# The adaLN modulation of a hybrid layer: silu(c) times w_ada in column groups of TensorE, norms on VectorE, modulation on VectorE and ScalarE

**Trace summary.** The page is one execution under the profiler, slowest core; times in us unless marked ns, Lnnn a source line. Parts: engine busy times, 40 slices in busy tenths (PEclk is TensorE's granted clock), DMA queues, the critical chain, the costliest instruction groups (busy, mean ns, idle before and its releaser), DMA issues. The chain is left out here.

```text
span 678.5 us, 8563 instructions; the slowest of 8 cores (671.2 to 678.5 us)
## 1 busy us (share of the span) xinstructions
PE 525.6 (77%) x3194; PEld 455.1 (67%) x3194; DVE 463.0 (68%) x796; ACT 200.4 (30%) x419; POOL 267.2 (39%) x336
## 2 busy tenths in 40 slices
PE   5824789999999996898688486769785587659975
PEld 3624689999999875565366475668774577659832
DVE  0597932945844465866876639897779878986746
ACT  4300465233332233563143122433232311001120
POOL 0192445653550100001892399411398137822100
PEclk9855799999999998897878588677997669779979
DMA  8992021426226563010000200000000000002430
GB/s 246 338 332 66 20 94 63 113 83 192 88 78 175 165 202 108 24 46 1 0 1 0 71 1 24 24 23 1 1 1 0 1 1 1 0 1 89 160 124 31
DMA packets 15113, 50.72 MB, mean 75 GB/s; under 512 B 1504, under 2 KB 4960, under 8 KB 14048
## 3 DMA queue, kind: packets, MB, share of 16 engines
q1 hardware_dynamic: 15072, 50.18, 23.8%
HBM read 44.41 MB, written 5.77 MB: 74 GB/s over the span
## 5 line engine op out<-in xcount | busy, mean ns | idle before, releaser
L659 PE MATMUL PS<-HH,SPLIT 128*128 128x390 f32 x528 | 106.4, 333 | 9.9 <-DVE HL L545 7.7
L659 PEld LDWEIGHTS PS<-HH,SPLIT 128*128 128x128 f32 x528 | 88.1, 194 | 13.9 <-issue 9.5
L1334 POOL TENSOR_TENSOR LEFT<-INV,CST 128x512 f32<-128x512 f32 (+1 forms) x32 | 38.1, 1209 | 108.4 <-PE PS L1516 70.8
L1039 POOL TENSOR_TENSOR XS<-XS,TMP 128x112 f32<-128x112 f32 (+36 forms) x124 | 65.3, 526 | 9.7
L1037 POOL TENSOR_TENSOR TMP<-NT,XS 128x112 f32<-128x112 f32 (+36 forms) x124 | 61.8, 499 | 9.2
L1508 PE MATMUL PS<-PLACE 128*128 128x128 f32 x288 | 48.0, 317 | 16.7 <-DVE PLACE L1422 16.6
L659 PE MATMUL PS<-HL,SPLIT 128*128 128x390 f32 (+1 forms) x264 | 57.9, 328 | 0.0
L553 DVE SCALAR_TENSOR_TENSOR X<-PS,PRM,X 128x128 f32<-128x128 f32 x72 | 19.4, 343 | 54.1 <-ACT X L355 54.1
L1508 PEld LDWEIGHTS PS<-PLACE 128*128 128x128 f32 x288 | 43.5, 229 | 18.5 <-DVE PLACE L1422 18.1
L1422 DVE TENSOR_TENSOR PLACE<-PS,RH 128x512 f32<-128x512 f32 (+1 forms) x60 | 37.1, 633 | 23.5 <-PE PS L1508 21.6
L279 POOL TENSOR_TENSOR SPLIT<-WR,SPLIT 128x1024 fp32r<-128x1024 f32 x11 | 27.8, 2525 | 46.6 <-ACT SPLIT L339 46.6
(11 more groups left out here) (246 smaller groups left out, 1221.7 us busy)
## 6 DMA issues: line engine op xcount, KB each, us to landing
WR<-in_w_slots SPq DMA_DIRECT2D x27, 512.0 KB, 5.3
LEFT<-in_w_ada SPq DMA_DIRECT2D x8, 1024.0 KB, 18.2
keys<-X SPq DMA_DIRECT2D x8, 576.0 KB, 5.2
KR<-keys SPq DMA_DIRECT2D x12, 384.0 KB, 3.9
X<-in_xt SPq DMA_DIRECT2D x8, 520.0 KB, 10.5
RSTD<-in_w_ada SPq DMA_DIRECT2D x4, 512.0 KB, 4.6
LEFT<-in_w_ada SPq DMA_DIRECT2D x4, 512.0 KB, 5.1
CS<-in_consts SPq DMA_DIRECT2D x2, 512.0 KB, 12.2
```

The costliest lines, as they stand in the source:

```text
L659: m = pe.matmul(PS[:, slot_banks(n) + b, 0:hi - lo], w[:, n % 2, k, :], h[:, k, lo:hi], start=(k == 0 and term == 0), stop=(k == KD - 1 an ...
L1039: step = pool.tensor_tensor(XS[:, j + 1:32, 0:left], XS[:, j + 1:32, 0:left], t, ALU.add)
L1334: last = eng.tensor_tensor(dst[u][:, 0:n].rearrange("p g (b n) -> p g b n", b=4), INV[:, p % 2, which, 2 * pos:2 * pos + n, :].unsqueeze(2 ...
```

**Timings so far.**

| | us |
|---|---|
| time, median of 3 runs | 680.1 (679.36 to 680.44) |
| span of the profiled execution, slowest core | 678.5 |
| median less that span | 1.6 |
| spans of the eight cores | 671.2 to 678.5 |
| TensorE busy in the span | 525.6 (77%) |
| VectorE busy | 463.0 (68%) |
| GpSimd busy | 267.2 (39%) |
| ScalarE busy | 200.4 (30%) |

**Task.**

```python
c_act = jax.nn.silu(c)                                   # (1, 1024)
mod = c_act @ w_ada + b_ada                              # w_ada (1024, 3072)
shift, scale, gate = jnp.split(mod, 3, axis=-1)
h = rms_norm(x, g_pre) * (1.0 + scale) + shift           # x (1024 tokens, 1024)
proj = h @ w_in                                          # (1024, 3328)
# attention and a bidirectional RWKV-7 mix on the columns of proj, then
out = concat(...) @ w_out
x = x + gate * rms_norm(out, g_post)
```

**Modification.** The product of silu(c) with w_ada goes to TensorE for all eight rows. VectorE spreads each column of silu(c) to 32 equal columns (`CB`), the stationary operand. The moving operand is a row of w_ada, in four pieces of 512 columns; piece j uses columns 32j to 32j+31 of the array and so writes partitions 32j to 32j+31 of PSUM bank 6, accumulating over the eight rows. Each group of 32 partitions then holds 32 copies of 512 sums. ScalarE copies the bank to SBUF, four transposes with the identity bring the sums to the partitions of their features in bank 7, and VectorE adds the biases from there. The eight products with `RSTD` are all on VectorE. Tiles 1, 3, 5 and 7 are modulated by ScalarE, the even ones by VectorE; edges and all low parts are on VectorE. GpSimd keeps only the low weights. There are six buffers for rows of w_ada. The first slot's weights are loaded behind row 3 and the kept constants behind row 5.

```diff
-        ADA = 5
-        WA = [LEFT[:, u * 2 * D:(u + 1) * 2 * D] for u in range(ADA)]
-        ACC = LEFT[:, ADA * 2 * D:(ADA + 1) * 2 * D]
+        in_left = 6
+        WA = [LEFT[:, k % in_left * 2 * D:(k % in_left + 1) * 2 * D] for k in range(KD)]
+        CB = LEFT[:, in_left * 2 * D + XW:][:, 0:KD * 32].rearrange("p (k n) -> p k n", k=KD)
+        MODS = own_h[:, 0:HALF]
...
+        H_BY_ACT, H_BY_DVE = (1, 3, 5, 7), (0, 2, 4, 6)
# SyncE
                 for k in range(KD):
-                    if k >= ADA and k - ADA in ROWS_BY_PE:
-                        sp.wait_ge(p_ada, ROWS_BY_PE.index(k - ADA) + 1)
-                    elif k >= ADA:
-                        sp.wait_ge(d_acc, 2 * ROWS_BY_DVE.index(k - ADA) + 2)
-                    sp.dma_start(WA[k % ADA], w_ada[k * P:(k + 1) * P, 0:2 * D]).then_inc(s_ada[k % ADA], 16)
-                for n in range(WRING):
+                    if k >= in_left:
+                        sp.wait_ge(p_ada, k - in_left + 1)
+                    sp.dma_start(WA[k], w_ada[k * P:(k + 1) * P, 0:2 * D]).then_inc(s_ada[k], 16)
+                    if k == 3:
+                        sp.dma_start(WR[:, 0], w_slots[0]).then_inc(s_w[0], 16)
+                    if k == 5:
+                        sp.dma_start(CST[:, :], consts[:, 0:KEPT]).then_inc(s_ident, 16)
+                for n in range(1, WRING):
                     sp.dma_start(WR[:, n], w_slots[n]).then_inc(s_w[n], 16)
-                sp.dma_start(CST[:, :], consts[:, 0:KEPT]).then_inc(s_cst, 16)
...
                         sp.wait_ge(p_mod, 1)
-                        sp.wait_ge(d_xn, len(NORMED_BY_DVE))
-                        sp.wait_ge(g_xn, len(NORMED_BY_POOL))
+                        sp.wait_ge(d_xn, KD)
# GpSimd
-                pool.wait_ge(d_rs, 1)
-                for k in NORMED_BY_POOL:
-                    pool.wait_ge(s_x[k], 16)
-                    pool.tensor_tensor(X[:, k], X[:, k], RSTD[:, :], ALU.mult).then_inc(g_xn, 1)
                 low(0)
-                for k in range(1, KD, 2):
-                    pool.wait_ge(a_hh, k + 1)
-                    pool.tensor_tensor(HL[:, k], X[:, k], HH[:, k].bitcast(F32), ALU.subtract).then_inc(g_hl, 1)
                 low(1)
# ScalarE
+                def modulate(k):
+                    act.wait_ge(d_xn, k + 1)
+                    act.activation(X[:, k], X[:, k], ACT.Identity, scale=AM[:, k:k + 1], bias=BM[:, k:k + 1]).then_inc(a_h, 1)
+
+                def h_high(k):
                     act.wait_ge(d_h, k + 1)
                     act.activation(HH[:, k], X[:, k], ACT.Copy).then_inc(a_hh, 1)
+                high(0)
+                act.wait_ge(p_ada, KD)
+                act.activation(MODS, PS[:, 6, :], ACT.Copy).then_inc(a_mods, 1)
+                act.wait_ge(d_mod, 2)
+                modulate(1)
+                for k in range(0, KD, 2):
+                    h_high(k)
+                    if k + 3 < KD:
+                        modulate(k + 3)
+                    h_high(k + 1)
# VectorE
+                dve.wait_ge(d_c, 2)
+                dve.tensor_copy(CB, CACT[:, :].unsqueeze(2).broadcast_to((P, KD, 32))).then_inc(d_cb, 1)
...
-                for n, k in enumerate(ROWS_BY_DVE):
-                    ... (reciprocal ahead of the second row, and the sums in ACC)
+                dve.wait_ge(a_rs, 1)
+                dve.reciprocal(RSTD[:, :], RSTD[:, :]).then_inc(d_rs, 1)
                 dve.wait_ge(d_rs, 1)
-                for k in NORMED_BY_DVE:
+                for k in range(KD):
+                    dve.wait_ge(s_x[k], 16)
                     dve.tensor_tensor(X[:, k], X[:, k], RSTD[:, :], ALU.mult).then_inc(d_xn, 1)
                 dve.wait_ge(p_mod, 1)
-                (three pairs of additions from PS[:, 6])
+                turned_mods = PS[:, 7, :].rearrange("p (b g r) -> p g b r", b=4, g=4)[:, :, :, 0]
+                by_group = lambda a: a.rearrange("p (g b) -> p g b", g=2)
+                dve.tensor_tensor(by_group(AM[:, :]), turned_mods[:, 2:4], by_group(prms("b_scale", 0, KD)), ALU.add)
+                dve.tensor_tensor(by_group(BM[:, :]), turned_mods[:, 0:2], by_group(prms("b_shift", 0, KD)), ALU.add).then_inc(d_sum, 1)
...
                 modulate(0)
-                for k in range(KD):
+                edges(0)
+                for k in range(1, KD, 2):
+                    edges(k)
                     if k + 1 < KD:
                         modulate(k + 1)
-                    (HL for even k)
+                    h_low(k - 1)
+                    if k + 1 < KD:
+                        edges(k + 1)
+                    h_low(k)
# TensorE
-                (rows 1 and 3 by 16 single columns each, then 16 of ACC)
+                groups = [slice(32 * j, 32 * j + 32) for j in range(4)]
+                pe.wait_ge(d_cb, 1)
+                for k in range(KD):
+                    pe.wait_ge(s_ada[k], 16)
+                    for j, rows in enumerate(groups):
+                        m = pe.matmul(PS[rows, 6, :], CB[:, k], WA[k][:, j * HALF:(j + 1) * HALF], start=(k == 0), stop=(k == KD - 1))
                     m.then_inc(p_ada, 1)
+                pe.wait_ge(a_mods, 1)
+                pe.wait_ge(s_ident, 16)
+                for j in range(4):
+                    m = pe.transpose(PS[:, 7, j * P:(j + 1) * P], MODS[:, j * P:(j + 1) * P], cst("ident"))
                 m.then_inc(p_mod, 1)
```

More of the change, by code:

```diff
@@ L174, in project @@
         s_prm, s_cst, s_x = sem("params_loaded"), sem("constants_loaded"), [sem(f"x_loaded{k}") for k in range(KD)]
-        s_ada = [sem(f"w_ada_loaded{u}") for u in range(ADA)]
+        s_ada = [sem(f"w_ada_loaded{k}") for k in range(KD)]
         s_w = [sem(f"w_loaded{u}") for u in range(WRING)]
         g_one, a_c, d_c = sem("ones_ready"), sem("c_tanh"), sem("c_silu")
-        a_sq, p_sq, a_rs, d_rs, d_xn, g_xn = (sem(n) for n in ("x_squares", "squares_summed", "x_norms", "inverse_x_norms", "x_normed_by_dve", "x_normed_by_pool"))
-        d_acc, p_mod, d_mod = sem("ada_sums"), sem("mod_summed"), sem("mod_ready")
-        d_h, a_hh, d_hl, g_hl, a_ho = (sem(n) for n in ("h_ready", "h_hi_ready", "h_lo_by_dve", "h_lo_by_pool", "own_h_ready"))
+        a_sq, p_sq, a_rs, d_rs, d_xn = (sem(n) for n in ("x_squares", "squares_summed", "x_norms", "inverse_x_norms", "x_normed"))
+        s_ident, d_sum = sem("identity_loaded"), sem("mod_sums")
+        d_cb, p_ada, a_mods, p_mod, d_mod = sem("c_spread"), sem("mod_rows"), sem("mod_rows_taken"), sem("mod_turned"), sem("mod_ready")
+        a_h, d_hm, d_h, a_hh, d_hl, a_ho = (sem(n) for n in ("h_by_act", "h_by_dve", "h_ready", "h_hi_ready", "h_lo_ready", "own_h_ready"))
         a_wh, g_wl, p_mm, p_own = sem("w_hi_ready"), sem("w_lo_ready"), sem("slot_projected"), sem("own_slot_projected")
@@ L312, in _ @@
                     gate_row(n - 3)
-                pool.wait_ge(s_cst, 64)
+                pool.wait_ge(s_cst, 48)
                 pool.wait_ge(d_q, 1)
@@ L529, in modulate, with edges, h_low @@
                 def modulate(k):
-                    if k in NORMED_BY_POOL:
-                        dve.wait_ge(g_xn, NORMED_BY_POOL.index(k) + 1)
-                    else:
-                        dve.wait_ge(d_xn, NORMED_BY_DVE.index(k) + 1)
-                    dve.tensor_scalar(X[:, k], X[:, k], AM[:, k:k + 1], BM[:, k:k + 1], ALU.mult, ALU.add).then_inc(d_mod, 1)
-                    dve.wait_ge(d_mod, k + 3)
+                    dve.wait_ge(d_xn, k + 1)
+                    dve.tensor_scalar(X[:, k], X[:, k], AM[:, k:k + 1], BM[:, k:k + 1], ALU.mult, ALU.add).then_inc(d_hm, 1)
+                def edges(k):
+                    if k in H_BY_ACT:
+                        dve.wait_ge(a_h, H_BY_ACT.index(k) + 1)
+                    else:
+                        dve.wait_ge(d_hm, H_BY_DVE.index(k) + 1)
                     ends = X[:, k].rearrange("p (c n) -> p c n", n=HALO)[:, :, 0:HALO:HALO - 1]
                     dve.tensor_tensor(ends, ends, edge, ALU.mult).then_inc(d_h, 1)
+                def h_low(k):
+                    dve.wait_ge(a_hh, k + 1)
+                    dve.tensor_tensor(HL[:, k], X[:, k], HH[:, k].bitcast(F32), ALU.subtract).then_inc(d_hl, 1)
                 modulate(0)
-                for k in range(KD):
+                edges(0)
+                for k in range(1, KD, 2):
+                    edges(k)
                     if k + 1 < KD:
                         modulate(k + 1)
-                    if k % 2 == 0:
-                        dve.wait_ge(a_hh, k + 1)
-                        dve.tensor_tensor(HL[:, k], X[:, k], HH[:, k].bitcast(F32), ALU.subtract).then_inc(d_hl, 1)
+                    h_low(k - 1)
+                    if k + 1 < KD:
+                        edges(k + 1)
+                    h_low(k)
                 def shift(n, dst):
@@ L629, in _ @@
                     m.then_inc(p_sq, 1)
[L630 to L634, removed]
```

(10 more changed lines are left out.)

19 lines of the change are left out of this document (7 added, 12 removed).

**Estimate beforehand.** The front before the second slot was taken as the limit: DMA, then VectorE, then making h. Gains of 15.4 (first modulation earlier) and 6.5 us (shared modulation) sum to 21.9, 680.1 to 658.2 us; 8-of-10 range 655.0 to 665.0.

**Outcome.** The kernel now needs 3.1% less time.

The changed kernel takes 658.55 us (median), the kernel before 679.73 beside it: ratio 0.9686, 95% interval 0.9670 to 0.9701. A second series of the same kernel (c1) gave 659.02 against 679.94, ratio 0.9695 (0.9680 to 0.9709). One execution of the first series (690.7 us) and one in each of e1, e4, e8 and e9 ran in a slower state, with a lower granted clock on one die; the medians count it, the ratios and their intervals do not. The profiled execution took 658.27 us and spans 656.5. The forecast was 658.2 and 656.6.

A forecast was written before the change was run, and what follows sets the result against it.

The forecast's parts named there:

- What bounds the front and what is behind it: Front in three stages (DMA, VectorE, making h); TensorE gapless behind the second slot, whose start moves from 91.03 to 69.1 us.
- DMA sets the last row: w_ada loads: DMA, not arithmetic, sets this stage; at 333 GB/s the last row is in at 47.0 us.
- Column groups side by side: TensorE, w_ada rows: four groups run together, 0.85 us a row at full clock, 1.71 at half, plus 0.2 tail.
- Taking and turning: After the last row: ScalarE's bank copy 0.69 us, four transposes 0.85 + 0.25 at half clock; first modulation at 51.3.
- The norms hidden: Eight products with RSTD on VectorE, 9.9 us, end between 41.7 and 43.8, 7 us before the modulation needs them.
- The modulation stage: First modulation to second slot: sharing modulations between VectorE and ScalarE cuts 24.35 to 17.8 us, gaining 6.5.
- (b): Rival, chance 0.18: TensorE eats part of the saving; first form, column groups run serially at full clock, 660 us.
- Its second form: w_ada rows: each group's passes in order, only neighbours overlap, 4.27 us a row at half clock; 667 us; shared chance 0.18.
- its third: Column groups share as hoped, but the first slot stays at half clock, 5.8 us lost; 664 us; shared chance 0.18.
- (c): Rival, chance 0.05: w_ada groups run serially and the clock falls; slower than before, 683.6 us.
- (d): Rival, chance 0.03: gain at second slot given back later by a late transfer or gate sums; perhaps 670 to 680 us.
- The rule against the change: Skill's rule: weight loads pass matmuls only across differing row groups, matmuls strictly ordered; a row's eight pieces would follow each other.

The follow-up runs named there:

- e1: Changed kernel with all four pieces of a row on the same 32 array columns and four banks, ScalarE taking four 32x512 pieces; 662.44 us, ratio 0.9747.
- e4: Changed kernel with six of the eight products with RSTD back on GpSimd, ahead of its first low weights; 657.21 us, ratio 0.9669.
- e8: Changed kernel with only the second slot's high weights moved ahead of the copy of the own tokens' h on ScalarE; 657.88 us, ratio 0.9679.
- e9: Changed kernel with only the identity's constants ahead of the last rows, added clock-holding matmuls, and second slot's high weights before the own-h copy; 656.00 us, ratio 0.9654.
- e5: Changed kernel with only the identity's 64 KB of constants ahead of the last w_ada row and first slot's weights behind all rows; 656.62 us, ratio 0.9660.
- e2: Changed kernel with the earlier modulation stage: all eight modulations on VectorE, odd low parts on GpSimd; 663.19 us, ratio 0.9757.

**Why the prediction held, point by point.**

- **What bounds the front and what is behind it: right.** TensorE has hardly a gap behind the second slot before or after; what the front gave, the end got. But the second slot starts at 70.26, not at the forecast 69.1. Core 3 to core 6, 91.03 to 70.26 is 20.8 us, and from there to the end it was 587.5 and is 586.2, another 1.3; that rest, which the forecast left as it was, differs by 5 to 6.5 us between cores in either kernel, and so the change's own share is the 21.0 of the means (14.4 and 6.6, where 15.4 and 6.5 were forecast) and not 21.9. That the span was met within 0.1 us is luck.
- **DMA sets the last row: right, its size off by 1.0 us.** 47.0 was forecast, 47.9 and 48.2 measured. The landings are not evenly spaced: the sixth row starts at 40.03 and the seventh at 45.34, 5.3 us for one row and the constants, which 333 GB/s would bring in 4.3; why is not shown. e5 shows that bytes move it at the rate assumed (832 KB, 2.5 to 2.7 us).
- **Column groups side by side: right.** Forecast 0.85 and 1.71 with 0.2 of tail, measured 1.06 and 1.93. e1 shows the other case, 3.46 us. The clock fell as assumed, from the fifth row on. Taking and turning: 0.60 and 1.12 for 0.7 and 1.1; 4.35 us from the last row's start to the modulation, 4.3 forecast.
- **The norms hidden: right,** with 7.6 us of idle VectorE before the sums, and with the products beside GpSimd's low weights held up by some 2 us (11.46 us for eight; 9.3 in e5, without the overlap). e4 shows that their move carries none of the gain.
- **The modulation stage: 17.77 for 17.8, with a term off.** ScalarE's modulation takes 1.25 us, not 1.05, inside its bounds. It cost nothing because ScalarE's later copies wait for VectorE's edges anyhow. The near tie with TensorE is in the rows: its last records end at 70.0, GpSimd at 70.2. Over the cores TensorE ends 16.8 to 17.8 us behind the first modulation, 17.1 as a mean, where 17.6 was forecast; e8 measures what the tie is worth, 0.3 us at the second slot.
- **The rivals.** (b) in its first form is e1: forecast 660 without the extra ScalarE pieces, 662.4 with them. Its second form would have a row take 4.27 us at half clock, and it takes 1.93; against its third stands the clock of 0.96 from 60 us on, while the first slot runs. (c) did not appear where it could: e1, serial on 32 columns, ran at a clock of 1.00, and the point of 5.8 us a row was never near. (d) is excluded by 128.8 busy of 130 us and by the own slots, which come 130.5 us behind the second slot as a mean, and 130.8 before.
- **The rule against the change.** On four groups, too, the trace disagrees with the half of the rule that is on weight loads: each group's weights are loaded while the matmul of the group before it runs, over the same rows (in the first row, all four matmuls and all eight loads start between 24.76 and 24.82 us), and the row takes 1.06 us where one group takes 3.46. With the other half, strict order, the trace agrees: the matmuls of a row start and end in order, some 0.007 us apart, and that does not keep them from running together. The step from it to eight pieces in a row, one behind another, was wrong. The Trainium skill (TensorE: Matmul & The Clock Gate, Part 3, "Measured speedup vs the span model") has 2.38 times for three column tiles and 3.07 for four row tiles; the 3.3 for four column groups here lies above both.

**What to carry to other kernels.**

A vector times a wide matrix, streamed by DMA, can go through TensorE with the matrix as the moving operand on four column groups; what is to be asked is only whether one row's price is below the time between two landings, and from there on only bytes ahead of the last row and the tail behind it count. Split a stage so that no VectorE sum, product or tensor-scalar with its operands in SBUF lies beside a GpSimd one: an eight-column step on the path can wait for a 2.3 us subtraction off it. When two engines end a stage within a microsecond of each other, speeding up one of them gives no more than their distance (e8: 0.8 us earlier on GpSimd, 0.3 us earlier in the second slot).

**What the runs showed of the hardware that I had not expected.**

- TensorE busy without a gap ran at either level of the clock. In the kernel before, single-column matmuls followed each other for 12.24 us and had 0.50 from 29 us on:

```profile
26.40 12.24 PE L635 MATMUL PS<-CACT,LEFT 128*128 128x1 f32 x64 [2.57 <-DMA LEFT<-in_w_ada]
```
```profile
30.00:32.00 2.00, 2.00 (x11) 2.00 (x10) 2.00 (x2) 0.00 (x0) 0.09 (x1) 0.50 1.03 352
```

  In e1 matmuls of 512 columns on 32 array columns, one behind another, had 1.00 from 24 to 52 us. In the changed kernel the same matmuls, side by side and then idle until the next row, had 1.00 at first and 0.50 from 34 us on.
- A VectorE sum or product waits for a running GpSimd operation, whatever its own size, if its operands are in SBUF (1.83 against 0.17 us for eight columns, 1.27 against 0.35 for 128), and passes it with one operand in PSUM. A reciprocal of 128x1024, from SBUF to SBUF, does not wait (6.54 us beside GpSimd, 6.55 without, in e5), so not every kind does.
- The last w_ada row's landing scatters between executions: means over eight cores of 47.9 and 48.2 for the same kernel, 47.3 in e2 and 46.7 in e4 with the same loads. One profile doesn't settle 1 us there.
